# Modulation products in pairs of slabs beside the first projection, and another ending, in a hybrid decoder layer

**Profiler page.** One profiled execution on the slowest core, in us unless ns is written; L12 is line 12 of the kernel. 1 busy time (PEld: TensorE's weight loads), 2 busy tenths in 40 slices (PEclk: granted clock), 3 DMA queues, 4 the chain that ended last, 5 costly groups with the idle time before them and its releaser, 6 DMA issues.

```text
span 2142.9 us, 36563 instructions
## 1 busy us (share of the span) xinstructions
PE 2006.5 (94%) x13066; PEld 1732.7 (81%) x13066; DVE 1050.6 (49%) x1324; ACT 799.5 (37%) x1075; POOL 435.1 (20%) x501
## 2 busy tenths in 40 slices
PE   2887999999999998999989999999999999999994
PEld 0111787787999997989979899999988889999893
DVE  4812232332437667766687555555663333333334
ACT  3001222222334443544434546557463233332332
POOL 0000000000105766766676300000000000000001
PEclk9999999999999999999999999999999999999997
DMA  8999988987543443344433445443547877777762
GB/s 320 410 410 383 343 326 327 336 317 276 185 150 125 131 135 117 120 130 131 136 113 113 154 158 175 143 162 127 174 177 287 311 262 268 265 250 284 272 247 98
DMA packets 129151, 473.90 MB, mean 221 GB/s; under 512 B 14640, under 2 KB 15472, under 8 KB 128960
## 3 DMA queue, kind: packets, MB, share of 16 engines
q1 hardware_dynamic: 122256, 445.70, 58.3%
q0 software_dynamic: 4816, 18.10, 2.4%
q10 hardware_dynamic: 2016, 9.42, 1.1%
HBM read 463.09 MB, written 10.07 MB: 221 GB/s over the span
## 4 chain that ended last, share of the span: by engine, by line
PE 71%; DMA 10%; POOL 6%; DVE 5%; issue 4%; ACT 1%; ACTq 1%; SPq 1%; POOLq 0%; DVEq 0%
PE m L407 21%; PE m L409 21%; PE m L408 21%; DMA ada_ring<-in_ada 6%; DMA ada_ring_x<-in_ada 3%; PE aux L425 3%; PE aux L531 3%; DVE w_lo L865 1%; PE aux L513 1%; POOL s_tmpp L1292 1%; POOL s_tmpp L1289 1%; DVE x L1216 1%; ACT w_hi L561 1%; PE aux L489 1%; POOL s_h__105 L1288 1%
## 5 line engine op out<-in xcount | busy, mean ns | idle before, releaser
L407 PE MATMUL m<-h_hi,w_hi 128*128 128x320 f32 x3584 | 1124.9, 314 | 4.8 <-DVE w_lo L865 4.8
L408 PE MATMUL m<-h_lo,w_hi 128*128 128x320 f32 x3584 | 1109.3, 310 | 0.0
L409 PE MATMUL m<-h_hi,w_lo 128*128 128x320 f32 x3584 | 1109.3, 310 | 0.0
L865 DVE TENSOR_TENSOR w_lo<-w_raw,w_hi 128x1024 fp32r<-128x1024 f32 x456 | 575.7, 1277 | 846.1 <-ACT w_hi L561 845.2
L561 ACT ACTIVATE w_hi<-w_raw 128x1024 fp32r<-128x1024 f32 x456 | 477.7, 1056 | 871.4 <-PE m L409 858.8
L407 PEld LDWEIGHTS m<-h_hi,w_hi 128*128 128x128 f32 x3584 | 674.7, 188 | 76.0 <-issue 62.1
L408 PEld LDWEIGHTS m<-h_lo,w_hi 128*128 128x128 f32 x3584 | 675.1, 188 | 0.8
L409 PEld LDWEIGHTS m<-h_hi,w_lo 128*128 128x128 f32 x3584 | 674.8, 188 | 0.0
L425 PE MATMUL aux<-ada_ring,c_T 128*32 128x512 f32 x512 | 122.7, 613 | 24.1 <-DMA ada_ring<-in_ada 23.9
L425 PEld LDWEIGHTS aux<-ada_ring,c_T 128*32 128x32 f32 x512 | 17.5, 108 | 122.6 <-DMA ada_ring<-in_ada 119.6
L425 PE MATMUL aux<-ada_ring_x,c_T 128*32 128x512 f32 x512 | 83.8, 611 | 9.3 <-DMA ada_ring_x<-in_ada 9.0
(11 more groups left out here) (237 smaller groups left out, 1544.2 us busy)
## 6 DMA issues: line engine op xcount, KB each, us to landing
w_raw<-in_w SPq DMA_DIRECT2D x456, 512.0 KB, 3.8
ada_ring<-in_ada SPq DMA_DIRECT2D x128, 512.0 KB, 9.0
ada_ring_x<-in_ada SPq DMA_DIRECT2D x128, 512.0 KB, 6.4
gate_ring<-in_ada SPq DMA_DIRECT2D x128, 512.0 KB, 6.1
x<-in_x ACTq DMA_DIRECT2D x1, 5120.0 KB, 17.0
x<-in_x POOLq DMA_DIRECT2D x8, 640.0 KB, 5.8
out_y<-x SPq DMA_DIRECT2D x7, 640.0 KB, 2.9
part_b<-part_b POOLq DMA_DIRECT2D x4, 688.0 KB, 3.4
```

The source lines that it names most:

```text
L407: mm(out, w_hi, hi[:, k, :], start=k == k0, stop=False)
L408: mm(out, w_hi, lo[:, k, :], start=False, stop=False)
L409: last = mm(out, w_lo, hi[:, k, :], start=False, stop=k == k0 + nk - 1)
L865: tt(W_LO[:, c % RING], RAW[:, c % RING].rearrange("p (k n) -> p k n", k=2), W_HI[:, c % RING].bitcast(F32), SUB).then_inc(w_lo_done, 1)
```

**Starting point.**

- time, median of 3 (lowest to highest): 2142.33 us (2141.99 to 2143.35)
- profiled execution: time, span: 2144.56 us, 2142.9 us
- TensorE (PE) busy: 2006.5 us, 94% of the span
- VectorE (DVE), ScalarE (ACT), GpSimd (POOL) busy: 49%, 37%, 20%
- P (207 to 532 us of the span): PE busy, DMA share, rate: 318.98 us, 0.87, 322 GB/s
- 2109.8 to 2120.3 us: PE, DVE, ACT busy: 1.78, 6.55, 4.01 us
- 2120.3 to 2142.9 us: DVE, ACT, POOL busy, rate: 16.02, 4.50, 8.62 us, 232 GB/s
- chain that ended last, by engine: PE 71%, DMA 10%, POOL 6%, DVE 5%, issue 4%

**Task.**

```python
mod = c @ w_ada + b_ada                      # 9 x 12288
shift, scale, gate = jnp.split(mod, 3, axis=-1)
h = _rmsnorm(x, g_norm) * (1.0 + scale) + shift
proj = h @ w_in                              # 4096 x 10240
# branch A: gated conv; branch B: conv, RG-LRU; branch C: diagonal SSM, GLU
mixed = jnp.concatenate([out_a, out_b, out_c], axis=-1) @ w_out
x = x + gate * mixed
y = _rmsnorm(x, g_final)
```

**Change tried.** In P each weight slab is now preceded by two modulation slabs, where every second one was preceded by four. SyncE's program for P is written anew to match: two modulation slabs, then one weight slab, in turn. O keeps its blocks of four.

In the ending: VectorE takes the last group's residual straight from PSUM, row by row, and ScalarE squares each row into `OT`, which TensorE adds to the sum of squares by itself. ScalarE multiplies each group of X by the final gain right after its squares, in O. VectorE then does all of the final products, one for four rows of X (two for the first group). GpSimd has no part in the ending.

```diff
 # sync, P
-            for n in range(3):
-                sp.wait_ge(w_lo_done, n + 1)
-                sp.dma_start(RAW[:, n], a["w"][RING + n]).then_inc(w_landed[n], 16)
-            with sp.Fori(0, first // (2 * RING) - 1) as r:
-                quad_back(r, 0)
-                raw_back(r, 3)
-                raw_back(r, 4)
-                quad_back(r, 1)
-                raw_back(r, 5)
-                raw_back(r, 6)
-            last_r = first // (2 * RING) - 1
-            quad_back(last_r, 0)
-            raw_back(last_r, 3)
-            with sp.Fori(N_P * SPH // RING + 1, SLAB_O // RING + 1) as r:
+            with sp.Fori(0, first // (2 * RING) - 1) as r:
+                for n in range(RING):
+                    for m in (2 * n, 2 * n + 1):
+                        sp.wait_ge(ada_used, first + r * 2 * RING + m + 1)
+                        sp.dma_start(ADAX[:, m % RING], a["ada"][first + RING + r * 2 * RING + m]).then_inc(
+                            adax_landed[m % RING], 16)
+                    sp.wait_ge(w_lo_done, r * RING + n + 1)
+                    sp.dma_start(RAW[:, n], a["w"][(r + 1) * RING + n]).then_inc(w_landed[n], 16)
+            for n in range(RING):
+                sp.wait_ge(ada_used, 2 * first - 2 * RING + n + 1)
+                sp.dma_start(ADAX[:, n], a["ada"][2 * first - RING + n]).then_inc(adax_landed[n], 16)
+            with sp.Fori(N_P * SPH // RING, SLAB_O // RING + 1) as r:
 # tensor, P
                     for c in range(SPH):
-                        for sl in range(2 * c, 2 * c + 4) if c % 2 == 0 else ():
+                        for sl in (2 * c, 2 * c + 1):
                             pe.wait_ge(adax_landed[sl % RING], 128 * jj + 64 * part + 16 * (sl // RING + 1))
                             ada_slab(part, sl, ADAX[:, sl % RING])
 # tensor, ending
-            pe.wait_ge(ysq_used, 32 + 1)
-            mm(A0[2][:, 0:T], ONES, SQS[:], start=True, stop=True).then_inc(pe_tail, 1)
+            pe.wait_ge(ysq_used, 28 + 1)
+            mm(A0[2][:, 0:T], ONES, SQS[:], start=True, stop=False)
+            for b in range(BLK):
+                pe.wait_ge(ysq_done, 28 + b + 1)
+                last = mm(A0[2][:, 0:T], ONES, OT[:, b, :], start=False, stop=b == BLK - 1)
+            last.then_inc(pe_tail, 1)
 # scalar, group_o
+                if last_group:
+                    fn(RST2[:, 0:1], EPSC[:], ACT.Sqrt)
+                    for b in range(BLK):
+                        act.wait_ge(res_b_done, b + 1)
+                        fn(OT[:, b, :], X[:, 4 * j + b, :], ACT.Square).then_inc(ysq_done, 1)
+                    return
...
+                g_rows(j)
+            def g_rows(j):
+                for b in range(BLK):
+                    k = 4 * j + b
+                    last = fn(X[:, bass.ds(k, 1), :], X[:, bass.ds(k, 1), :], ACT.Copy,
+                              scale=PAR[:, bass.ds(C_GF + k, 1)])
+                last.then_inc(g_scaled, 1)
 # scalar, ending
-            for g in range(FIN_DVE, ADA_J):
-                for b in range(BLK):
-                    k = 4 * g + b
-                    act.wait_ge(fin_pool, k - 4 * FIN_DVE + 1)
-                    last = fn(X[:, k, :], X[:, k, :], ACT.Copy, scale=PAR[:, C_GF + k:C_GF + k + 1])
-                last.then_inc(fin_act, 1)
+            g_rows(N_O - 1)
 # vector, group_o
+                if last_group:
+                    for b in range(BLK):
+                        bank_ready(Q_O + j, b, SLAB_O + j * SPG + SPG)
+                        row = X[:, 4 * j + b, 0:TP]
+                        stt(row, M[:, b, 0:TP], MOD[:, 2, b, 0:1], row, MUL, ADD)
+                        then(tt(OTS[:, b], MS[:, b], MOD[:, 2, b, 1:9].unsqueeze(2).to_broadcast([P, DB, DS]), MUL))
+                        tt(XS[:, 4 * j + b], XS[:, 4 * j + b], OTS[:, b], ADD).then_inc(res_b_done, 1)
+                    return
 # vector, ending
-            for g in range(FIN_DVE):
-                for b in range(BLK):
-                    k = 4 * g + b
-                    last = stt(X[:, k, :], X[:, k, :], col(C_GF + k), RST2[:], MUL, MUL)
-                    if k == 1:
-                        last.then_inc(fin_dve, 1)
-                last.then_inc(fin_dve, 1)
+            for g in range(ADA_J):
+                dve.wait_ge(g_scaled, g + 1)
+                for k, n in ((0, 2), (2, 2)) if g == 0 else ((4 * g, 4),):
+                    tt(X[:, k:k + n, :], X[:, k:k + n, :], RST2[:].unsqueeze(1).to_broadcast([P, n, T]),
+                       MUL).then_inc(fin_dve, 1)
 # gpsimd, ending
-            wait(rstd2_done, 1)
-            for k in range(4 * FIN_DVE, KT):
-                tt(X[:, k, :], X[:, k, :], RST2[:], MUL).then_inc(fin_pool, 1)
```

More of the change, by code:

```diff
@@ L276, in build @@
             sem, ["mix_hi_done", "mix_lo_done", "x_back", "gacc_out", "gsel_done", "gmod_done"])
-        y_done2, ysq_done, yroot, rstd2_done, fin_dve, fin_pool, out_y = map(
-            sem, ["res_done", "ysq_done", "yroot", "rstd2_done", "fin_dve", "fin_pool", "out_y"])
-        ysq_used, lru_act, staged_a, c_done, fin_act = map(sem, ["ysq_used", "lru_act", "staged_a", "c_done", "fin_act"])
+        y_done2, ysq_done, yroot, rstd2_done, fin_dve, out_y = map(
+            sem, ["res_done", "ysq_done", "yroot", "rstd2_done", "fin_dve", "out_y"])
+        ysq_used, lru_act, staged_a, c_done = map(sem, ["ysq_used", "lru_act", "staged_a", "c_done"])
+        g_scaled, res_b_done = sem("g_scaled"), sem("res_b_done")
         pe_tail, pool_passed, act_passed = sem("pe_tail"), sem("pool_passed"), sem("act_passed")
@@ L289, in build @@
         MIX_AT = (6, 8, 11, 13)
-        FIN_DVE = 6
         @block.sync
@@ L377, in _ @@
                 sp.dma_start(a["y"][0, :, 2 * half:2 * half + 2], X[:, 2 * half:2 * half + 2]).then_inc(out_y, 16)
-            for g in range(1, FIN_DVE):
+            for g in range(1, ADA_J):
                 sp.wait_ge(fin_dve, g + 2)
-                sp.dma_start(a["y"][g], X[:, 4 * g:4 * g + 4]).then_inc(out_y, 16)
-            for g in range(FIN_DVE, ADA_J):
-                sp.wait_ge(fin_act, g + 1 - FIN_DVE)
                 sp.dma_start(a["y"][g], X[:, 4 * g:4 * g + 4]).then_inc(out_y, 16)
```

**Effect.** Run time went down by 1.1%.

The changed kernel takes 2118.5 us (median of 4, 2116.63 to 2119.84) against 2142.16 us before: a ratio of 0.9888, 95% interval 0.9876 to 0.9901, 24 us faster. The profiled execution has a span of 2117.0 us, 25.9 less than before.

What follows compares the result with a forecast made beforehand. In P, TensorE was taken to be short of work only where modulation slabs land late; the ending was a path from last eviction to last stores. 2142.3 - 9 (P) - 10 (ending) = 2123 us, range 2114 to 2134.

Steps and rivals of the forecast that it cites:

- 9 us in P: P: 24 us of late-slab waits less 14 for extra blocks gives 10; 9 kept, as some waits will stay.
- 10 in the ending: Last eviction to the end: 4.6 before the first product, 4 from the products, 1 from the stores, say 10 us.
- asking for each pair two weight slabs ahead: P: with slots also freed sooner, expected to remove nearly all the wait for late modulation slabs, 24 us over eight parts.
- The loss of about 2.95 us per part: P: once a part four slabs come singly, the block taking 4.87 us, not 1.92; 24 us over eight parts.
- 1 us of waits: P: allowance for waits that stay, lowering the gain from 10 to 9 us.
- The price of twice as many blocks: P: four extra blocks a part, each 0.1 us plus a start gap of about 0.24, some 0.44; 14 us in all.
- From the last matmul to the first product: Ending: eviction, three of four residual rows and running sum of squares leave; 5.5 us in place of 10.1.
- The products: Ending: 24 products (16.02 us) become eight of 1280 elements on VectorE at 1.49 each, 11.9 us, about 4 less.
- The stores: Ending: last stores end nearer 5 to 6 us after the last product, not 6.6; 1 us gained, but they can limit.
- The way to slower: P: pairs run as two lone slabs, 2.6 us not 1.3; half of 64 pairs costs 41, gives 2164; slower 0.05.

**Why the prediction was right, and where it missed.**

The prediction said 2123 us, range 2114 to 2134, from 9 us in P and 10 in the ending. Measured were 2118.5 us, 24 less than before, with 15.0 us from P and 11.4 from the ending in the traces. The direction and both places were right. What frees P of its wait was put down to the wrong part of the change; the price of more blocks was put too high, the start of P was left out, and of the ending's gain one cause was not seen. The wrong mechanism did little harm to the total by luck: the change moved the loads and split the blocks together, and pairs with the loads where they were made P only 4 us shorter when tried alone.

**The main cause is the order of the loads in P, and not the pairs: by itself it is worth 12 to 19 of the 24 us.** The prediction put the gain down to asking for each pair two weight slabs ahead and to freeing slots sooner. The four combinations, all with the new ending, say otherwise:

| | old load order | new load order |
|---|---|---|
| blocks of four: time; P in the trace | 2134.67; 329.7 us | 2115.88; 311.9 us |
| pairs: time; P in the trace | 2130.98; 325.7 us | 2118.5; 314.0 us |

The load order is worth 19 us with blocks of four and 12 us with pairs (18 and 12 by P in the traces). Pairs in place of fours are worth little: in either order the intervals of the ratios of pairs and of fours to the kernel before overlap (0.9925 to 0.9958 and 0.9945 to 0.9974 in the old one, 0.9876 to 0.9901 and 0.9857 to 0.9890 in the new one). In the traces P is 4 us shorter with pairs in the old order and 2 us longer in the new one. What the old order does is seen in the queue of the kernel before (SPq: start us, us, what it issued, how many):

```profile
365.57 8.96 SPq L328 DMA_DIRECT2D w_raw<-in_w  x2
375.27 2.21 SPq L322 DMA_DIRECT2D ada_ring_x<-in_ada  x4
380.74 1.44 SPq L328 DMA_DIRECT2D w_raw<-in_w  x2
382.40 4.16 SPq L322 DMA_DIRECT2D ada_ring_x<-in_ada  x4
```

SyncE issues in program order. The second of the two weight loads waits until 374.2 for a low part that VectorE makes from a high part that ScalarE wrote only at 371.7, after it had emptied the PSUM banks at the part's end. TensorE began on the four modulation slabs at 372.01 and freed their slots from then on, but the loads into them went out from 375.27 and landed one by one from 381.1: the block at 381.17 took 4.87 us instead of 1.92. In the changed kernel the weight load asks only for a low part that TensorE is about to use, so it doesn't hold the modulation loads back:

```profile
327.90 1.21 SPq L318 DMA_DIRECT2D ada_ring_x<-in_ada  x2
329.42 1.01 SPq L321 DMA_DIRECT2D w_raw<-in_w  x1
332.57 0.86 SPq L318 DMA_DIRECT2D ada_ring_x<-in_ada  x2
333.69 0.33 SPq L321 DMA_DIRECT2D w_raw<-in_w  x1
```

SyncE's own waits between 210 and 520 us say the same (what it waited for: us in total, times, longest us), in the kernel before, in the changed kernel, and with pairs in the old order:

```profile
SPq L328 <- DVE w_lo L865: 144.1, 33, 8.8
SPq L322 <- PE aux L425: 46.9, 44, 1.8
```

```profile
SPq L318 <- PE aux L407: 176.0, 59, 3.5
```

```profile
SPq L325 <- DVE w_lo L868: 56.3, 33, 5.4
```

The first and the last are waits of weight loads for low parts. In the changed kernel P's loads have none: SyncE waits there only for TensorE to free slots of modulation slabs. ScalarE now waits 180 us in all for weight slabs that land later (190 to 535 us), and it costs TensorE nothing: in the trace every low part of P is done at least 5.5 us before its slab begins, most of them 7 to 9 us, where it was 8 to 17 before.

**The loss of about 2.95 us per part** was read from one block. It holds as a mean: a part took 40.1 us, and with blocks of four and no late slab it takes 37.2. But in two of the parts the late block lost only 1.7 and 1.9 us, and another block most of the rest. The loss went in every part. The prediction kept 1 us of waits; after P's first slab none was left.

**The price of twice as many blocks** was estimated at 0.44 us for each extra block, 14 us in all. Pairs follow each other at 4.71 us, two of them 9.41, where a block of four and its two weight slabs took 9.09: 0.32 us, 10 us in all. This is the term that was mis-sized. The estimate charged each extra start the gap of 0.24 us between slabs that came singly, but the trace marks those gaps as waits for a transfer; two pairs take 0.22 us more than a block of four, and that leaves 0.1 for the start.

**The start of P** wasn't in the sum. The first part became 3.3 us shorter and the seven others 1.7 each, which makes the 15.0; so 1.6 us come from the start. There the first weight slab needs only two modulation slabs ahead of it: in the new load order the first part takes 44.8 us with pairs and 47.7 with fours.

**From the last matmul to the first product** the prediction took eviction, three of four residual rows and the running sum of squares off the path: 5.5 us in place of 10.1. Measured were 5.5, and 10.2 before. It was an estimate without terms of its own; no run took these steps one by one.

**The products** were to take 11.9 us, from a product of 1280 elements elsewhere (1.49 us); they took 11.37, of 1.48 each and starting somewhat closer. But the reason of the gain was only half seen. In the kernel before GpSimd multiplied eight rows beside VectorE; VectorE's products in that stretch and after it (stretch us, length, busy us and count, granted clock of TensorE, DMA share, GB/s):

```profile
2120.30:2129.00 8.70, 8.70 (x9) 0.50 0.20 76
2129.10:2136.40 7.30, 7.23 (x16) 0.50 0.81 332
```

The two stretches cut one product in two. By their starts, products beside GpSimd follow each other at 1.07 us and later ones at 0.46. So the eight rows that GpSimd took off VectorE slowed eight of VectorE's own by 4.8 us in all, more than the 3.7 us that VectorE would have needed for them. With 32 products of one row on VectorE alone, the products took 14.9 us instead of 16.0 and the stretch from the first product to the end 18.3 instead of 22.6.

The other 3 us of that lie behind the last product, 3.4 us instead of 6.6, and by the trace come from the order in one queue again. In the kernel before the rows of GpSimd's two groups were finished by ScalarE at 2129.6, but their stores stand in SyncE's program behind those of VectorE's groups, the last of which was ready at 2136.3:

```profile
2128.35 8.34 SPq L380 DMA_DIRECT2D out_y<-x  x5
2129.07 0.56 ACT L847 ACTIVATE x<-x,par 128x320 f32<-128x320 f32 x1 [0.51 <-POOL x L1345]
2136.73 1.38 SPq L383 DMA_DIRECT2D out_y<-x  x2
```

Three stores of 640 KB were thus left for the end, and one with the 32 products. No run moved the stores alone.

Merging four rows into one product, with the gain scaled elsewhere, gave another 2.4 us (15.9). With GpSimd put back on two groups beside the merged products it rose again to 19.1 us. The Trainium skill, GPSIMD Engine Reference, section Specifications, says that GpSimd's interfaces to SBUF (the on-chip memory) are shared with VectorE, with contention where VectorE's instruction has two SBUF inputs; these products have two, and the traces agree. On the merging, the Trainium skill, VectorE: DVE Perf Modes, section on the TRN2 errata, says that the SBUF latency is paid between instructions, once for a large tile and once for each small one; 0.355 us a row in products of four against 0.465 alone goes that way, though the one-row products also had a different form (two multiplications each), so the runs don't isolate it.

**The stores** were given 5 to 6 us after the last product, and took 4.5. They now run at about 410 GB/s through most of the ending, less than the rate of the products (5.24 MB in 11.37 us would be 461 GB/s); so I estimate that faster products would bring little more.

**The way to slower** that was named, pairs split by a late second slab, did not occur in the changed kernel (no pair after the first above 1.16 us). Pairs in the old load order show it in part: about once in a part one or two pairs took 1.5 to 3.2 us instead of 1.07, and P 325.7 us instead of 314.0.

**What to carry to other kernels.**

Where one queue issues loads of two kinds, look at the queue's own timeline, not only at the transfers: a load that waits for a late slot holds back every load behind it, and asking for it early in the program makes it the brake. Put it where its slot is surely free, as long as its ring still covers the delay (here low parts were still ready 5.5 us ahead or more). And before giving GpSimd a share of elementwise work beside VectorE, compare VectorE's mean in the stretch where both run with its mean after.

**What was not expected of the hardware.**

GpSimd and VectorE slow each other, and seem to take turns by whole instruction. With 320 elements on both, each began a product every 1.07 us, where VectorE alone began one every 0.46. With 1280 elements on VectorE and 320 on GpSimd, each began one every 2.06 us; VectorE's took 2.14 us in place of 1.48, and GpSimd's 2.10 in place of 1.10. With larger instructions on VectorE the small ones of GpSimd thus took nearly twice as long. That both keep the same pace, one for one, is what suggests the turns; no run shows the mechanism.
